# Slice 0's far columns in two loads, and the first norm's sums one query block later

### What does this kernel compute?

```python
h = rms_norm(x, pre_norm_g)                        # over the 1024 features
qa, ka, va, za, qb, kb, vb, zb = split(h @ w_in)
oa = window_attention(qa, ka, va, sinks)           # 8 heads, two chunks back
ob = differential_attention(qb, kb, vb)            # 4 heads, two softmax maps each
mix = concat(oa * silu(za), norm(ob) * silu(zb)) @ w_out
x = x + rms_norm(mix, post_g)
x = x + sigmoid(x @ w_gate) * rms_norm(p @ w_ple, ple_g)
```

### Which lines change?

Columns 272 to 1039 of x's slice 0 are loaded by two transfers of 384 columns with a semaphore each, instead of by one of 768; ScalarE makes the high part of each as it lands. GpSimd no longer waits for a far load at slice 0, since it reads near columns only. TensorE runs `spread_all` after `qb1` instead of after `qb0`.

```diff
+        far_in = [mk.sem(f"far_in{n}") for n in range(2)]
...
             sp.dma_start(x_raw[0][:, 0:NEAR], xT[:, 0, 0:NEAR]).then_inc(near_in, 16)
-            sp.dma_start(x_raw[0][:, FAR], xT[:, 0, FAR]).then_inc(x_in[0], 16)
+            for n, columns in enumerate(CHUNK_COLUMNS[1:]):
+                sp.dma_start(x_raw[0][:, columns], xT[:, 0, columns]).then_inc(far_in[n], 16)
             load_part("v0", HEAD, head_in["v0"])
...
             pe.wait_ge(x_g_done, KT)
-            own_blocks("qb", "qb", [(0, spread_all)])
+            own_blocks("qb", "qb", [(1, spread_all)])
...
             x_high_part(0, 0)
-            act.wait_ge(x_in[0], 16)
-            x_high_part(0, 1)
-            x_high_part(0, 2)
+            for n in range(2):
+                act.wait_ge(far_in[n], 16)
+                x_high_part(0, n + 1)
...
             for k in range(KT):
-                pool.wait_ge(x_in[k], 16)
+                if k > 0:
+                    pool.wait_ge(x_in[k], 16)
                 pool.tensor_scalar(x_g[:, k, :], x_raw[k][:, OWN], g_pre[:, k:k + 1], None, ALU.mult).then_inc(x_g_done, 1)
```

### What did one profiled run look like?

The page is one execution under the profiler, slowest core; times in us unless marked ns, Lnnn a source line. Parts: engine busy times, 40 slices in busy tenths (PEclk is TensorE's granted clock), DMA queues, the critical chain, the costliest instruction groups (busy, mean ns, idle before and its releaser), DMA issues.

```text
span 220.9 us, 3880 instructions; the slowest of 8 cores (219.0 to 220.9 us)
## 1 busy us (share of the span) xinstructions
PE 213.2 (97%) x1571; PEld 197.3 (89%) x1571; DVE 112.1 (51%) x221; ACT 82.3 (37%) x169; POOL 56.0 (25%) x45
## 2 busy tenths in 40 slices
PE   8699997999999999999999999999999999999994
PEld 2399995999979998979989989998999989999993
DVE  1368996597257051438311058945511944138382
ACT  3459978402152105236431027310321532226051
POOL 2143911759017004906604004500000000030000
PEclk9999999999999999999999999999999999999999
DMA  5999959476787500020602075143585169995002
GB/s 100 236 357 295 335 147 345 118 223 233 205 248 203 215 0 0 3 95 0 220 0 74 21 197 185 22 185 108 141 265 205 62 193 315 318 281 201 0 26 80
DMA packets 15010, 35.66 MB, mean 161 GB/s; under 512 B 2816, under 2 KB 7168, under 8 KB 14864
## 3 DMA queue, kind: packets, MB, share of 16 engines
q1 hardware_dynamic: 14848, 35.40, 51.6%
q10 hardware_dynamic: 144, 0.01, 0.1%
HBM read 34.08 MB, written 1.44 MB: 161 GB/s over the span
## 4 chain that ended last, share of the span: by engine, by line
PE 82%; DVE 6%; DMA 5%; ACT 4%; issue 2%; SPq 1%; DVEq 0%
PE wide L538 12%; PE wide L539 11%; PE wide L540 11%; PE bank L564 7%; PE wide L816 7%; PE wide L564 6%; DMA x_first<-xT 5%; PE wide L839 4%; PE wide L629 3%; DVE early L1316 3%; PE bank L652 3%; PE wide L828 3%; PE bank L608 2%; PE wide L789 2%; PE bank L641 2%
## 5 line engine op out<-in xcount | busy, mean ns | idle before, releaser
L538 PE MATMUL wide<-x_hi,w_hi 128*128 128x384 f32 (+1 forms) x208 | 68.8, 331 | 1.9 <-DVE x_lo L1291 1.4
L539 PE MATMUL wide<-x_lo,w_hi 128*128 128x384 f32 (+1 forms) x208 | 66.3, 319 | 0.0
L540 PE MATMUL wide<-x_hi,w_lo 128*128 128x384 f32 (+1 forms) x208 | 66.2, 318 | 0.0
L538 PEld LDWEIGHTS wide<-x_hi,w_hi 128*128 128x128 f32 x208 | 39.2, 188 | 5.1 <-ACT x_hi L977 3.0
L539 PEld LDWEIGHTS wide<-x_lo,w_hi 128*128 128x128 f32 x208 | 39.2, 189 | 0.0
L540 PEld LDWEIGHTS wide<-x_hi,w_lo 128*128 128x128 f32 x208 | 39.1, 188 | 0.0
L1224 POOL TENSOR_TENSOR w_lo<-w_raw,w_hi 128x1024 fp32r<-128x1024 f32 x8 | 19.3, 2411 | 35.3 <-ACT w_hi L969 35.1
L564 PEld LDWEIGHTS bank<-x_gained,w_raw 128*128 128x128 f32 x128 | 16.3, 190 | 1.8 <-issue 1.5
L564 PE MATMUL bank<-x_gained,w_raw 128*128 128x144 f32 x128 | 17.3, 289 | 0.0
L564 PE MATMUL wide<-x_gained,w_raw 128*128 128x144 f32 x128 | 16.4, 287 | 0.0
L564 PEld LDWEIGHTS wide<-x_gained,w_raw 128*128 128x128 f32 x128 | 16.0, 190 | 0.1
(11 more groups left out here) (218 smaller groups left out, 325.2 us busy)
## 6 DMA issues: line engine op xcount, KB each, us to landing
w_raw<-w_in SPq DMA_DIRECT2D x24, 512.0 KB, 5.5
w_raw<-w_out SPq DMA_DIRECT2D x6, 512.0 KB, 10.7
w_raw<-w_gate SPq DMA_DIRECT2D x6, 512.0 KB, 9.0
w_raw<-kb_cache SPq DMA_DIRECT2D x4, 512.0 KB, 5.5
w_raw<-vb_cache SPq DMA_DIRECT2D x4, 512.0 KB, 6.2
x_first<-xT SPq DMA_DIRECT2D x2, 520.0 KB, 9.1
x_middle<-xT SPq DMA_DIRECT2D x2, 520.0 KB, 12.4
early<-xT SPq DMA_DIRECT2D x2, 520.0 KB, 15.0
```

The lines of the kernel that those rows point to most:

```text
L538: pe.matmul(out, hi, x_hi[:, k, columns], start=start, stop=False)
L539: pe.matmul(out, hi, x_lo[:, k, columns], start=False, stop=False)
L540: return pe.matmul(out, lo, x_hi[:, k, columns], start=False, stop=stop)
```

### How fast was the old version?

| | |
|---|---|
| time, median of 2 runs | 223.02 us (222.53 to 223.51) |
| the profiled execution's own time | 222.69 us |
| its span on the slowest core (core 2), the others | 220.9 us, 219.0 to 220.5 us |
| busy: TensorE / VectorE / ScalarE / GpSimd | 97% / 51% / 37% / 25% |
| chain that ended last: TensorE / VectorE / DMA / ScalarE | 82% / 6% / 5% / 4% |
| granted TensorE clock, mean of each core | 0.998 to 1.000 |
| HBM traffic | 34.08 MB read, 1.44 MB written, mean 161 GB/s |

### What was predicted before the run?

TensorE, busy 97% of the span, was taken to set the end. Terms -1.4 (wait before the spread), -0.1 (early idleness) and +0.2 (slice 2 delayed) gave -1.3 us, 223.0 to 221.7 us, range 220.8 to 222.9.

### Faster or slower?

Faster: a run takes 0.62% less time than it did.

| | before | after |
|---|---|---|
| median of all timed executions (32 and 33) | 223.44 us | 221.56 us |
| ratio after to before | | 0.9938, 95% interval 0.9914 to 0.9961 |
| profiled execution's own time | 222.69 us | 221.39 us |
| span of the slowest core, the others | 220.9 us, 219.0 to 220.5 us | 219.6 us, 217.5 to 219.4 us |

What follows compares the result with a forecast made beforehand.

Steps and rivals of the forecast that it cites:

- this wait: TensorE between qb0 and the spread of the sums: 1.44 us of waiting for the sums' low half, forecast to go.
- its filler: Query block qb1, moved ahead of the spread, with no TensorE work added; a query block takes 2.0 to 2.2 us.
- the reason that the filler is long enough: Before the spread: qb1 ends near 37.3, after the low half of the sums is finished at 36.87.
- a sum of -1.3 us: Whole kernel: -1.4 for the wait before the spread, -0.1 and +0.2 for the split load; 223.0 to 221.7 us.
- the early wait: TensorE before slice 0's far columns, 1.38 us; its removal brings almost nothing, as the wait moves to slice 2.
- -0.1: TensorE early in the kernel: at best the few tenths of idleness around 15.5 and 16.1 us shrink.
- +0.2 us: Load queue ahead of slice 2: one more issue of about 0.4 us delays slice 2 and all that follows by 0.2.
- The slip of the queries: Scaled queries after the later spread: from 47.5 to about 47.9 us, which should not bite.
- slack of about a microsecond: Scaled queries at about 47.9 us; TensorE needs their place only after the first window keys and values, near 49.

### Why the prediction came out, and which of its steps failed

**Main cause, shown.** The gain comes from running the sums' spread one query block later. With that line alone changed the kernel took 0.9903 of the time before (0.9869 to 0.9937), and 0.9908 when run again; with the two loads alone it took 1.0025 (0.9984 to 1.0065). TensorE used to stand still between its first query block and the spread, because VectorE finished the low half of the sums later. Now the second block fills that time, and from the start of the first query block to the first window keys it takes 9.23 us instead of 10.92 on the slowest cores, 9.21 instead of 10.84 in the mean of the eight. The prediction named this wait, its filler and the reason that the filler is long enough; and it forecast a sum of -1.3 us, 221.7 us. Measured: 221.56 us, ratio 0.9938, about -1.4 us.

**The size of the wait was off.** The prediction took 1.44 us, the idle time in the row of the spread. What went is 10.92 - 9.23 = 1.69 us. The idle time starts at the modelled end of the last matmul, but blocks that are ready follow each other every 1.95 us though one alone shows 2.20, so the time to win is from the point where the next block could have begun.

**Where the early wait went: this step failed.** The prediction said that TensorE, rid of its wait for slice 0's far columns, would end slice 1 earlier and wait for slice 2. It waited for slice 1 instead, 0.51 to 1.39 us on six of the eight cores and 1.16 us on the slowest: there slice 1's split began at 11.99 us, where it began at 10.03 on the slowest core before; in the mean of the eight cores it began at 10.84 against 9.83. The issue queue shows one reason, a load issued later; in the profiled execution it was issued at 3.04 instead of 2.58 us, since one more load stands ahead of it. That is 0.46 us, under half of the delay in the mean; the rest stays open. The conclusion, that splitting the load brings no gain, held: with the spread moved, the spans had a mean of 218.18 us with two loads and 218.21 with one.

The small terms for it, -0.1 and +0.2 us, were a guess, and the delay was sized too small. Slice 2's split, on which the 0.2 was put, began at 13.16 instead of 12.70 us in the mean of the eight cores. With the two loads and the spread left in place the mean span was 0.52 us longer than before (220.78 against 220.26), and with four loads 0.60 us longer than with two. The slowest core was 0.74 us later with two loads than with one on one chip and, with the spread left in place, 0.62 us later on another; neither comparison settles that by itself. So the sign of the +0.2 is shown, and its size with two loads differs from one comparison to the next.

**So the sum came out through errors against each other, and that it came out so closely is luck.** On the slowest core the spread moved alone gained 2.5 us on one chip and 1.9 on another, where the prediction had 1.4; the two loads took 0.6 to 0.7 us back, where it had a net 0.1. The two profiles by themselves give the same picture, -1.69 us for the wait and +0.45 for a later start of the first query block (33.75 against 33.30), together -1.24, close to the 1.3 us by which the span of the slowest core fell (220.9 to 219.6). But that start is of two different cores, and in the mean of the eight it came only 0.16 us later (32.38 against 32.22).

**The slip of the queries: the conclusion held on six of eight cores, the reason failed.** The prediction moved the scaled queries 0.4 us back and saw slack of about a microsecond. They did not move (13.40 us after the start of the first query block, 13.37 before), because the norm's factor was held elsewhere: a VectorE step on it began 0.27 us later after that start than before (8.48 against 8.21) but took 2.34 us instead of 2.58, and it took 1.24 us where it ran after GpSimd had ended its split of the window weights. What sets its end is GpSimd: in the eight profiles of this case, 57 of 64 cores had the step begin before that split ended, by 0.30 to 1.59 us, and on every one of them it ended 1.09 to 1.11 us after the split; on the other seven it took 1.24 us. The slack was also smaller than it looked: two of the eight cores now wait for the queries, 0.29 and 0.35 us, and with the spread moved alone four of eight did, up to 0.66 us. On one of the two:

```profile
36.57 1.06 ACT L971 ACTIVATE w_hi<-w_raw 128x1024 fp32r<-128x1024 f32 x1 [1.93 <-DMA w_raw<-w_in]
...
41.12 2.58 DVE L184 SCALAR_TENSOR_TENSOR early<-early 128x1040 f32<-128x1040 f32 x1 [3.62 <-ACT early L180]
...
47.16 4.19 PE L566 MATMUL wide<-x_gained,w_raw 128*128 128x144 f32 x32 [0.29 <-DVE qb L1324]
```

ScalarE waited 1.93 us for the window weights there, which put the GpSimd splits and the norm's factor back: that load, not the spread, set the date, and TensorE, with its own wait gone, now comes for the queries 1.7 us sooner.

The Trainium skill's page "SBUF — State Buffer" says, under "SBUF: two separate sides", that a VectorE operation with two SBUF inputs and a GpSimd operation that reads SBUF lock each other out of a shared port for a whole instruction. By that rule the VectorE step waits out the split, as here: on the slowest core after the change it ended at 42.23 + 2.34 = 44.57, that is 1.10 us after GpSimd's end at 43.47.

**A term the prediction did not have: the clock.** With the wait left ahead of the spread, three of eight cores in the profile with two loads alone dropped to the lower level of the granted clock, 1.2 GHz, about 2 us after it (0.50 in the stretch from 38 to 40 us of core 0), and their next three query blocks took 7.71 or 7.72 us instead of 6.04. On that chip 19 of 72 core spans of the kernel before had a mean clock under 0.995, and 24 of 96 with the two loads alone; with the spread moved alone it was 0 of 32. On another chip it was 22 of 88 before, 6 of 80 with the spread moved alone and 2 of 96 with the whole change. The time goes by the slowest core, and before the change that was one of these cores in 9 of 9 executions on the one chip and in 8 of 11 on the other. So with the spread moved alone the slowest core gained 2.5 us (222.10 to 219.60) where the mean of the cores gained 1.65, and 1.9 us (221.25 to 219.36) where the mean gained 1.67. Near as these means lie to the 1.69 us of the filled wait, they are not that wait alone: the cores with a mean clock of 0.995 or more gained 1.29 us (219.90 to 218.61) and 1.38 us (219.47 to 218.09), so part of what the filled wait gives is lost again behind it, on some cores in the wait for the queries, and fewer cores at a lower clock make up for it. The profile of the kernel before shows no such drop (0.998 or more on all cores), so it could not be read there.

The Trainium skill's page "TensorE: Matmul & The Clock Gate" states, under "What's actually happening", that idleness takes the engine to half rate and activity releases it. By that rule a filled wait also keeps the clock up, and the counts above agree; why the same 1.4 us lowered it on some cores and not on others stays open.

### What carries over to other kernels?

When an engine that sets the end waits for a short sum, put the next ready piece of its own work ahead of the consumer; size the gain by the distance between starts (10.92 to 9.23 us here) rather than by the idle time in brackets. Landing one piece earlier pays only if the pieces behind it in the same queue are not what the engine waits for next: here the wait moved by one slice, and four pieces cost 0.60 us of mean span over two. A change of two parts can be faster with one of them: the spread moved alone reached 0.9903 and 0.9908 of the time before, the whole change 0.9938 and 0.9952, though their intervals overlap. Before counting a later input as a delay, look for what already holds its chain, since here a GpSimd split absorbed it.

### What was not expected of the hardware?

- With the two loads alone, a wait of TensorE of 1.42 to 1.44 us was followed, about 2 us after its end, by a stretch of 2 us with a granted clock of 0.50 to 0.53 on cores 0, 1 and 4 of the profile, and by no drop on the five others with the same wait.
- An issue on SyncE's queue took 0.43 us for the first loads, and 3.20 us for slice 3 a few loads later, with two far loads (the profiled execution after, core 7; slice 3's issue on core 2 before took 0.74 us). Of the issues that began in the first 9 us, the longest took at most 1.54 us in the three profiles with one far load, and 2.09 to 3.92 us in each of the four with two:

```profile
3.98 0.59 SPq L466 DMA_DIRECT2D x_first<-xT  x1
...
5.35 3.20 SPq L466 DMA_DIRECT2D prob<-xT  x1
```

What held it there stays open.
